# Who makes the w_lo tiles: 46 of 282 split tiles move from GpSimd to VectorE

## The chip, the cores and the metric

The kernel runs on 8 cores of one Trainium2 chip; cores 0 to 3 are one die, cores 4 to 7 the other. Each core has its own TensorE (matmul), VectorE, ScalarE, GpSimd and SyncE, which only issues loads here. The cores share no data: the sequence of 256 tokens is cut into four bands of 64, and two cores take one band, each writing one half of the output channels. The metric is the device time of the slowest core, in microseconds.

## The reference

A decoder trunk of two layers on x of 1 x 256 x 2048, all in float32. The mixer is attention in layer 0 and a pooling mixer in layer 1; a gated MLP follows each.

```python
for i in range(DEPTH):                       # DEPTH = 2
    h = rmsnorm(x, norm_mix[i])
    if i % N_MIXERS == 0:
        mix = sliding_window_attention(h, attn_w_qkv[j], attn_q_gain[j], attn_k_gain[j],
                                       attn_sinks[j], rel_bias, attn_w_o[j])
    else:
        mix = multiscale_pool_mixer(h, pool_w[j], pool_scale[j])
    x = x + mix
    h = rmsnorm(x, norm_ffn[i])
    x = x + conv_gated_mlp(h, ffn_w_up[i], ffn_conv_w[i], ffn_conv_b[i], ffn_w_down[i])
```

The MLP is where most of the time goes: `u = h @ w_up` with 2 x 5632 columns, a causal convolution of width 3 over the tokens, `silu(gate) * val`, and `@ w_down`.

## The kernel before, in words

**Tiles.** All weights come as 282 units of 512 rows by 512 columns (128 partitions x 4 x 512 float32, 1 MiB). Unit u is loaded into `raw[u % 13]` by SyncE (`load`, L297). `raw` and `w_lo` are the same memory, so a slot is free for the next load when TensorE has finished the unit (`units_done`); SyncE waits for that 13 units back. In the attention stages it also keeps at most three loads on the way (L295).

**The split.** A product of float32 is made of three products of rounded numbers. ScalarE rounds the unit into `w_hi` (`split_hi`, L418), in one of 4 slots, so it can be at most four units ahead of TensorE. Then the rest is made in place: `w_lo = raw - w_hi`. VectorE does this in `split_lo` (L596) for 236 units, GpSimd in `split_lo_pool` (L351) for the 46 in `POOL_UNITS`. TensorE waits for the unit's w_lo (`wait_split`) and multiplies (`multiply`, L856 to L858): hi x hi, hi x lo, lo x hi, four times each; in the down projection of layer 1 two products do (`multiply_both`, L866 and L867).

**Stages.** Keys and values and queries (units 0 to 19), the attention blocks with the output projection (20 to 35), MLP 0 (36 to 167), the pooling mixer (168 to 171), MLP 1 (172 to 281). An MLP runs over 11 groups f of 512 columns. Each takes four units for the gate (half 0), four for the value (half 1), and, from the fourth group on, the down units of the group three before: four in layer 0 (12 units a period), two in layer 1 (10 units a period).

**Order.** Each engine's program is written out by hand, in the order in which it runs. In an MLP `finish_up(layer, f, half, u)` goes with the half before u: VectorE splits u+2, u+3 and u+4, then does the convolution's taps of that half (L757, eight instructions), for half 1 the product with the SiLU (L765), then splits u+5 and writes g_lo (L770). ScalarE casts the same units in the same order, with the copy of the rows (L511), the first tap (L523), the SiLU (L531) and g_hi (L534) between them. `plain` does the splits of the down units. In the attention blocks `attend(u, new, old)` does the same with the softmax (L684 to L701) and the output's halves (L712, which the next block's scores, L930, wait for); its splits are u+2 to u+5.

**What GpSimd does.** Bias masks (L363) and reciprocal roots (L274 to L285) in attention, h_lo (L392), the folding of squares and reciprocal roots between the stages, and the 46 splits: the last unit of each of the five attention blocks, the fourth unit of each up half from f = 1 on (20 in MLP 0, 20 in MLP 1), and one near the end. It has two semaphores' worth of bookkeeping: `lo_split` counts VectorE's, `lo_split_pool` GpSimd's.

Of the kernel before, what the change touches and what calls it, by code (L numbers as in the profile page):

```python
# [20 lines left out]
F32 = mybir.dt.float32  # L21
F32R = mybir.dt.float32r
I32 = mybir.dt.int32
ALU = mybir.AluOpType
# [9 lines left out]
LO_SLOTS, HI_SLOTS = 13, 4  # L34

DOWN_LAG = 3
# [16 lines left out]
def build_trunk(nc, x_in, cols_in, taps_in, sink_in, table_in, onehot_in, key_mask_in, ident_in, mirror_in, stack_in,  # L53
# [12 lines left out]
    FG = FC // UNIT_K  # L66
# [14 lines left out]
    def up_unit(layer, f, half):  # L81

        return U_MLP[layer] + 2 * DG * f + DOWN_UNITS[layer] * max(f - DOWN_LAG, 0) + half * DG

    def down_unit(layer, f):

        return up_unit(layer, f + DOWN_LAG, 1) + DG if f + DOWN_LAG < FG else down_unit(layer, f - 1) + DOWN_UNITS[layer]
# [18 lines left out]


    ATTEND_BLOCKS = [(U_Q + DG * (i + 1), i if i < NKV else None, i - 1 if i else None) for i in range(NKV + 1)]
    MLP_POOL_UNITS = [[up_unit(layer, f, half) + 3 for f in range(1, FG) for half in range(2)] for layer in range(2)]
    MLP_POOL_UNITS[1].append(down_unit(1, FG - 1 - DOWN_LAG) + 4)  # L110
    POOL_UNITS = [u + 5 for u, _, _ in ATTEND_BLOCKS] + MLP_POOL_UNITS[0] + MLP_POOL_UNITS[1]


    S_WO, S_MLP0, S_POOL, S_MLP1 = range(4)
# [115 lines left out]
    with ExitStack() as ctx:  # L230
        ps = ctx.enter_context(nc.psum_tensor("ps", [P, 8, UNIT_N], F32))

        def sem(name):
            return ctx.enter_context(nc.semaphore(name))

        unit_landed = [sem(f"unit_landed{s}") for s in range(LO_SLOTS)]
        hi_split, lo_split, lo_split_pool, units_done = sem("hi_split"), sem("lo_split"), sem("lo_split_pool"), sem("units_done")
        flags_landed, folded = sem("flags_landed"), sem("folded")
        means_ready = sem("means_ready")
        x_landed = [sem(f"x_landed{n}") for n in range(DG)]  # L240
# [84 lines left out]
        def _(pool):  # L325
# [20 lines left out]
                pool.wait_ge(folded, SQ_FOLDS - k)  # L346
                nc.gpsimd.tensor_tensor(sq_start[:, :, 0:k, :], sq_start[:, :, 0:k, :], sq_start[:, :, k:2 * k, :], ALU.add).then_inc(folded, 1)

            def split_lo_pool(u):
                pool.wait_ge(hi_split, u + 1)  # L350
                nc.gpsimd.tensor_tensor(w_lo[u % LO_SLOTS][:], raw[u % LO_SLOTS][:], w_hi[:, u % HI_SLOTS].bitcast(F32), ALU.subtract).then_inc(lo_split_pool, 1)  # L351

            def load_bias(g, half):

                if g:
# [17 lines left out]
            for u, new, old in ATTEND_BLOCKS:  # L373
                if new is not None:
                    for half in range(2 if new else 0):
                        load_bias(new, half)

                    pool.wait_ge(q_summed, new + 1)
                    mean_rsqrt(pool, nc.gpsimd, [head_ssq[0:WIN]], DH, [head_mean[0:WIN, 0]], head_mean[0:WIN, 0], head_mean[0:WIN, 1],
                               head_rinv[0:WIN], q_rinv, new * POOL_RSQRT_STEPS)  # L380
                    for half in range(2):
                        mask_bias(new, half)
                split_lo_pool(u + 5)
            pool.wait_ge(o_lo, 2 * NKV)
            pool.dma_start(taps[:], taps_in).then_inc(taps_landed, 16)

            for stage in (S_WO, S_MLP0, S_POOL):
                t = WIN - STAGE_FROM[stage]
                for n in range(DG):

                    pool.wait_ge(h_hi_ready, h_step(stage, n))
                    nc.gpsimd.tensor_tensor(h_win[:, 4 * n:4 * n + 4, t:2 * t], scaled_x[:, n % 2, :, 0:t], h_win[:, 4 * n:4 * n + 4, 0:t].bitcast(F32),  # L392
                                            ALU.subtract).then_inc(h_ready, 1)
                    if n:
                        pool.wait_ge(squared, DG * (stage + 1) + n + 1)
                        if n > 1:
                            pool.wait_ge(folded, SQ_FOLDS + (DG - 1) * stage + n - 1)
                        nc.gpsimd.tensor_tensor(squares_x[:, 0:4, 0:t], squares_x[:, 0:4, 0:t], squares_x[:, 4 * n:4 * n + 4, 0:t], ALU.add).then_inc(folded, 1)

                pool.wait_ge(means_ready, stage + 1)  # L400
                mean_rsqrt(pool, nc.gpsimd, [], D, [], token_mean[0:t, 0, 0:1], token_mean[0:t, 1, 0:1], token_rstd[0:t, 0:1], rstd_ready,
                           rstd_steps(stage) - POOL_RSQRT_STEPS + 1)
                if stage == S_POOL:

                    nc.gpsimd.tensor_tensor(token_rstd[0:t, 0:1], token_rstd[0:t, 0:1], token_is_real, ALU.mult).then_inc(rstd_ready, 1)
                if stage != S_MLP0:
                    for u in MLP_POOL_UNITS[0 if stage == S_WO else 1]:
                        split_lo_pool(u)

        @block.scalar  # L410
        def _(act):
# [178 lines left out]
        @block.vector  # L590
        def _(dve):
            def split_lo(u):
                if u >= UNITS or u in POOL_UNITS:
                    return
                dve.wait_ge(hi_split, u + 1)
                nc.vector.tensor_tensor(w_lo[u % LO_SLOTS][:], raw[u % LO_SLOTS][:], w_hi[:, u % HI_SLOTS].bitcast(F32), ALU.subtract).then_inc(lo_split, 1)  # L596
# [244 lines left out]
        def _(pe):  # L841
            def wait_split(u):

                by_pool = len([p for p in POOL_UNITS if p <= u])
                if u in POOL_UNITS:
                    pe.wait_ge(lo_split_pool, by_pool)
                else:
                    pe.wait_ge(lo_split, u + 1 - by_pool)

            def multiply(u, bank, act_hl, chunk0, tokens, first, ended):  # L850

# [323 lines left out]
```

## Time and profile before

| | |
|---|---|
| median of 2 runs | 1002.01 us (998.47 to 1005.56) |
| the profiled execution: its time, its span | 1003.72 us, 1001.9 us on core 4 |
| spans of the cores | 989.7 to 993.0 us on die 0, 999.3 to 1001.9 us on die 1 |
| busy: TensorE, VectorE, ScalarE, GpSimd | 895.3, 832.7, 673.8, 348.7 us |
| weights | 297.76 MB, mean 301 GB/s over the span |
| chain of waits, by engine | VectorE 35%, TensorE 28%, ScalarE 20%, GpSimd 7% |

The profile is of one execution, on its slowest core. A matmul's length in the profile is longer than its turn, since matmuls overlap; the busy time of TensorE counts overlaps once. In groups and waits, an engine's idle time is put down to whoever released it last.

### The profile page before, as it was taken

To read this page: it belongs to the slowest core of one execution; us is meant where nothing else is said; L and a number is where in the kernel's file an instruction comes from. 1 tells how busy PE (TensorE), PEld (TensorE's weight loads), DVE (VectorE), ACT (ScalarE), POOL (GpSimd) and SP (SyncE) were. 2 spreads that over 40 slices of the span, in tenths; PEclk is the share of its full clock that TensorE was granted. 3 is DMA by queue.
4 is the path that set the end of the run, shared out by engine and by line. 5 is a ranking of instruction groups with operands and counts; after the bars stand their busy time and mean duration, and the time that the engine had idled before them with its cause. 6 is when DMAs were issued, how large, how long until landed. Compare 5 with 4: busy or idle time off the path is not lost.

```text
span 1001.9 us, 10356 instructions; the slowest of 8 cores (989.7 to 1001.9 us)
## 1 busy us (share of the span) xinstructions
PE 895.3 (89%) x3894; PEld 572.0 (57%) x3894; DVE 832.7 (83%) x841; ACT 673.8 (67%) x714; POOL 348.7 (35%) x214
## 2 busy tenths in 40 slices
PE   3797798998999999999999999789988889988887
PEld 2565566665666666665665656555555555555555
DVE  5867878886889779799899898568889898898986
ACT  5365555666776767777778676467766866867764
POOL 4468652272331311321311303543333323323231
PEclk9799988998888888999999999789999999999998
DMA  8999745798999999999999999778999999999940
GB/s 245 338 324 325 257 132 185 260 333 279 326 323 306 322 331 326 337 345 341 336 344 346 343 337 344 269 252 289 343 331 311 341 343 340 336 339 341 342 162 11
DMA packets 46514, 301.42 MB, mean 301 GB/s; under 512 B 7293, under 2 KB 9655, under 8 KB 10368
## 3 DMA queue, kind: packets, MB, share of 16 engines
q1 hardware_dynamic: 45264, 297.76, 88.6%
q0 software_dynamic: 1200, 3.00, 1.4%
q8 instruction: 31, 0.51, 0.2%
q14 instruction: 19, 0.16, 0.1%
HBM read 300.43 MB, written 0.30 MB: 300 GB/s over the span
## 4 chain that ended last, share of the span: by engine, by line
DVE 35%; PE 28%; ACT 20%; POOL 7%; issue 6%; DMA 2%; SPq 1%; ACTq 0%; POOLq 0%; DVEq 0%
DVE w_lo L596 23%; ACT w_hi L418 18%; PE ps L856 8%; PE ps L858 8%; PE ps L857 8%; DVE y_val L757 3%; DVE y_gate L757 3%; ACT u_rows L511 2%; POOL token_rstd L275 2%; DVE y_val L765 1%; DMA x_win<-in_x 1%; DMA bias_a<-bias_rows_dram 1%; DVE probs L684 1%; POOL head_mean L274 1%; POOL bias_a L363 1%
## 5 line engine op out<-in xcount | busy, mean ns | idle before, releaser
L596 DVE TENSOR_TENSOR w_lo<-raw,w_hi 128x2048 fp32r<-128x2048 f32 x236 | 664.0, 2835 | 104.1 <-ACT w_hi L418 102.0
L418 ACT CAST w_hi<-raw 128x2048 fp32r<-128x2048 f32 x282 | 528.9, 1904 | 28.2 <-PE ps L858 23.0
L351 POOL TENSOR_TENSOR w_lo<-raw,w_hi 128x2048 fp32r<-128x2048 f32 x46 | 217.5, 4729 | 482.4 <-ACT w_hi L418 482.4
L856 PE MATMUL ps<-w_hi,h_win 128*84 128x512 f32 (+2 forms) x800 | 332.1, 415 | 41.7 <-POOL w_lo L351 22.0
L857 PE MATMUL ps<-w_lo,h_win 128*84 128x512 f32 (+2 forms) x800 | 325.6, 407 | 0.0
L858 PE MATMUL ps<-w_hi,h_win 128*84 128x512 f32 (+2 forms) x800 | 324.8, 406 | 0.0
L856 PEld LDWEIGHTS ps<-w_hi,h_win 128*84 128x84 f32 (+2 forms) x800 | 121.6, 152 | 130.9 <-POOL w_lo L351 36.5
L858 PEld LDWEIGHTS ps<-w_hi,h_win 128*84 128x84 f32 (+2 forms) x800 | 121.1, 151 | 72.5 <-issue 3.6
L857 PEld LDWEIGHTS ps<-w_lo,h_win 128*84 128x84 f32 (+2 forms) x800 | 121.6, 152 | 62.6 <-issue 3.3
L856 PE MATMUL ps<-w_hi,g_hl 128*82 128x512 f32 x176 | 71.4, 406 | 2.6 <-DVE w_lo L596 2.5
L858 PE MATMUL ps<-w_hi,g_hl 128*82 128x512 f32 x176 | 70.8, 402 | 0.0
L857 PE MATMUL ps<-w_lo,g_hl 128*82 128x512 f32 x176 | 70.7, 402 | 0.0
L531 ACT ACTIVATE y_gate<-y_gate 128x328 f32<-128x328 f32 (+1 forms) x22 | 9.9, 449 | 73.2 <-DVE y_gate L757 73.2
L534 ACT CAST g_hl<-y_val 128x328 fp32r<-128x328 f32 (+1 forms) x22 | 9.6, 438 | 71.0 <-DVE y_val L765 71.0
L866 PE MATMUL ps<-w_hi,g_hl 128*128 128x512 f32 x88 | 37.6, 427 | 13.3 <-DVE w_lo L596 10.4
L392 POOL TENSOR_TENSOR h_win<-scaled_x,h_win 128x336 fp32r<-128x336 f32 (+2 forms) x12 | 20.4, 1702 | 72.5 <-ACT h_win L422 72.5
L511 ACT ACTIVATE u_rows<-ps,token_rstd 84x512 f32<-84x512 f32 (+1 forms) x44 | 29.9, 679 | 20.0 <-PE ps L858 7.2
L757 DVE SCALAR_TENSOR_TENSOR y_val<-ps,taps,y_val 128x82 f32<-128x82 f32 (+1 forms) x176 | 39.2, 283 | 0.8
L757 DVE SCALAR_TENSOR_TENSOR y_gate<-ps,taps,y_gate 128x82 f32<-128x82 f32 (+1 forms) x176 | 39.2, 283 | 0.8
L523 ACT ACTIVATE y_val<-ps,taps 128x82 f32<-128x82 f32 (+1 forms) x88 | 29.0, 410 | 15.9 <-PE ps L1015 15.9
L856 PEld LDWEIGHTS ps<-w_hi,g_hl 128*82 128x82 f32 x176 | 27.1, 154 | 19.6 <-DVE w_lo L596 4.1
L867 PE MATMUL ps<-w_lo,g_hl 128*128 128x512 f32 x88 | 36.2, 412 | 0.0
(138 smaller groups left out, 697.1 us busy)
## 6 DMA issues: line engine op xcount, KB each, us to landing
raw<-in_w_units SPq DMA_DIRECT2D x260, 1024.0 KB, 8.9
raw<-in_w_last SPq DMA_DIRECT2D x22, 1024.0 KB, 8.2
bias_a<-bias_rows_dram POOLq DMA_DIRECT2D x4, 278.2 KB, 8.0
bias_b<-bias_rows_dram POOLq DMA_DIRECT2D x4, 278.2 KB, 10.8
x_old<-in_x SPq DMA_DIRECT2D x4, 256.0 KB, 8.7
x_win<-in_x SPq DMA_DIRECT2D x4, 168.0 KB, 10.6
taps<-in_taps POOLq DMA_DIRECT2D x1, 352.0 KB, 4.8
out<-x_half SPq DMA_DIRECT2D x2, 128.0 KB, 1.7
```

What stands on the lines that cost most here:

```text
L351: nc.gpsimd.tensor_tensor(w_lo[u % LO_SLOTS][:], raw[u % LO_SLOTS][:], w_hi[:, u % HI_SLOTS].bitcast(F32), ALU.subtract).then_inc(lo_split ...
L392: nc.gpsimd.tensor_tensor(h_win[:, 4 * n:4 * n + 4, t:2 * t], scaled_x[:, n % 2, :, 0:t], h_win[:, 4 * n:4 * n + 4, 0:t].bitcast(F32), ALU ...
L418: nc.scalar.copy(w_hi[:, u % HI_SLOTS], raw[u % LO_SLOTS][:]).then_inc(hi_split, 1)
L511: nc.scalar.activation(u_rows[0:t, half, :], ps[0:t, 4 + half, :], ACT.Identity, scale=token_rstd[0:t, 0:1]).then_inc(u_rows_ready, 1)
L523: tap = nc.scalar.activation(ys[half][:, k, 0:t - 2], ps[:, 6 + half, k * t + 2:(k + 1) * t], ACT.Identity, scale=taps[:, layer, 2, chunk: ...
L596: nc.vector.tensor_tensor(w_lo[u % LO_SLOTS][:], raw[u % LO_SLOTS][:], w_hi[:, u % HI_SLOTS].bitcast(F32), ALU.subtract).then_inc(lo_split, 1)
L757: tapped = nc.vector.scalar_tensor_tensor(y[:, k, 0:t - 2], ps[:, 6 + half, k * t + tap:k * t + tap + t - 2], taps[:, layer, tap, chunk:ch ...
L856: nc.tensor.matmul(o, hi, w_hi[:, hi_at, k, :], start=(first and k == 0), stop=False)
L857: nc.tensor.matmul(o, hi, w_lo[lo_at][:, k, :], start=False, stop=False)
L858: last = nc.tensor.matmul(o, lo, w_hi[:, hi_at, k, :], start=False, stop=(ended and k == UNIT_K - 1))
L866: nc.tensor.matmul(o, act_hl[:, k, 0:rows], w_hi[:, hi_at, k, :], start=(first and k == 0), stop=False)
L867: last = nc.tensor.matmul(o, act_hl[:, k, 0:rows], w_lo[lo_at][:, k, :], start=False, stop=(ended and k == UNIT_K - 1))
```

## The change

`split_lo_pool`, the list `POOL_UNITS` and the semaphore `lo_split_pool` go. VectorE's `split_lo` no longer skips a unit, and TensorE waits for one count. No other instruction is added, removed or reordered. As eleven lines fall away ahead of it, VectorE's L596 is L585 in the changed kernel, and so on.

```diff
-    MLP_POOL_UNITS = [[up_unit(layer, f, half) + 3 for f in range(1, FG) for half in range(2)] for layer in range(2)]
-    MLP_POOL_UNITS[1].append(down_unit(1, FG - 1 - DOWN_LAG) + 4)
-    POOL_UNITS = [u + 5 for u, _, _ in ATTEND_BLOCKS] + MLP_POOL_UNITS[0] + MLP_POOL_UNITS[1]
...
-            def split_lo_pool(u):
-                pool.wait_ge(hi_split, u + 1)
-                nc.gpsimd.tensor_tensor(w_lo[u % LO_SLOTS][:], raw[u % LO_SLOTS][:], w_hi[:, u % HI_SLOTS].bitcast(F32), ALU.subtract).then_inc(lo_split_pool, 1)
...
-                split_lo_pool(u + 5)
...
-                if stage != S_MLP0:
-                    for u in MLP_POOL_UNITS[0 if stage == S_WO else 1]:
-                        split_lo_pool(u)
...
             def split_lo(u):
-                if u >= UNITS or u in POOL_UNITS:
+                if u >= UNITS:
                     return
...
             def wait_split(u):
 
-                by_pool = len([p for p in POOL_UNITS if p <= u])
-                if u in POOL_UNITS:
-                    pe.wait_ge(lo_split_pool, by_pool)
-                else:
-                    pe.wait_ge(lo_split, u + 1 - by_pool)
+                pe.wait_ge(lo_split, u + 1)
```

VectorE in one period of MLP 1, before. A row is one instruction or a run of equal ones; the number behind `w_lo` and `raw` is that of a slot (62 to 74, and 49 to 61), so slots 67 and 71 are the ones that GpSimd fills.

```order
L596 TENSOR_TENSOR w_lo_65<-raw_52,w_hi 128x2048
L596 TENSOR_TENSOR w_lo_66<-raw_53,w_hi 128x2048
L596 TENSOR_TENSOR w_lo_68<-raw_55,w_hi 128x2048
L757 SCALAR_TENSOR_TENSOR y_val<-ps,taps,y_val 128x64 x8
L765 TENSOR_TENSOR y_val<-y_val,y_gate 128x4x64
L596 TENSOR_TENSOR w_lo_69<-raw_56,w_hi 128x2048
L770 TENSOR_TENSOR g_hl_125<-y_val,g_hl_125 128x4x64
L596 TENSOR_TENSOR w_lo_70<-raw_57,w_hi 128x2048
L596 TENSOR_TENSOR w_lo_72<-raw_59,w_hi 128x2048
L757 SCALAR_TENSOR_TENSOR y_gate<-ps,taps,y_gate 128x64 x8
L596 TENSOR_TENSOR w_lo_73<-raw_60,w_hi 128x2048
```

The same engine and place in the changed kernel:

```order
L585 TENSOR_TENSOR w_lo_66<-raw_53,w_hi 128x2048
L585 TENSOR_TENSOR w_lo_67<-raw_54,w_hi 128x2048
L585 TENSOR_TENSOR w_lo_68<-raw_55,w_hi 128x2048
L746 SCALAR_TENSOR_TENSOR y_val<-ps,taps,y_val 128x64 x8
L754 TENSOR_TENSOR y_val<-y_val,y_gate 128x4x64
L585 TENSOR_TENSOR w_lo_69<-raw_56,w_hi 128x2048
L759 TENSOR_TENSOR g_hl_125<-y_val,g_hl_125 128x4x64
L585 TENSOR_TENSOR w_lo_70<-raw_57,w_hi 128x2048
L585 TENSOR_TENSOR w_lo_71<-raw_58,w_hi 128x2048
L585 TENSOR_TENSOR w_lo_72<-raw_59,w_hi 128x2048
L746 SCALAR_TENSOR_TENSOR y_gate<-ps,taps,y_gate 128x64 x8
L585 TENSOR_TENSOR w_lo_73<-raw_60,w_hi 128x2048
```

The splits of slots 67 and 71 now stand in the row, each ahead of one other split and the eight taps.

VectorE at the end of an attention block, before: one split between the copy of the probabilities and the output's low halves.

```order
L596 TENSOR_TENSOR w_lo_64<-raw_51,w_hi 128x2048
L706 COPY pt_new<-ps 84x336
L596 TENSOR_TENSOR w_lo_65<-raw_52,w_hi 128x2048
L712 TENSOR_TENSOR o_hl<-ps,o_hl 64x2x84 x4
```

And in the changed kernel:

```order
L585 TENSOR_TENSOR w_lo_64<-raw_51,w_hi 128x2048
L695 COPY pt_new<-ps 84x336
L585 TENSOR_TENSOR w_lo_65<-raw_52,w_hi 128x2048
L701 TENSOR_TENSOR o_hl<-ps,o_hl 64x2x84 x2
L585 TENSOR_TENSOR w_lo_66<-raw_53,w_hi 128x2048
```

The split that was GpSimd's now stands between the two output halves.

## Rows read from the trace of the kernel before

**Rows 1.** Spans and mean granted TensorE clock: slowest core, both dies

```profile
core 4: 1001.9 us, clock 0.939
...
die 0 (median of its cores): 991.4 us, clock 0.972
die 1 (median of its cores): 999.6 us, clock 0.939
```

**Rows 2.** Windows of core 4; stretch, length, busy times, PEclk, DMA share, GB/s

```profile
core 4: us, PE busy (x) PEld busy (x) DVE busy (x) ACT busy (x) POOL busy (x), PEclk, DMA share, GB/s
237.00:397.00 160.00, 159.16 (x631) 104.52 (x630) 135.32 (x130) 113.91 (x110) 45.88 (x10) 0.82 0.98 320
400.00:612.00 212.00, 203.84 (x901) 130.42 (x900) 187.02 (x162) 156.97 (x139) 46.13 (x10) 1.00 1.00 341
444.10:479.98 35.88, 34.43 (x154) 22.01 (x152) 31.73 (x29) 26.66 (x24) 9.23 (x3) 1.00 1.00 341
699.00:988.00 289.00, 254.39 (x1106) 149.50 (x1105) 258.98 (x253) 207.33 (x207) 92.72 (x20) 1.00 0.91 309
829.54:860.41 30.87, 27.61 (x122) 16.23 (x121) 27.85 (x26) 22.47 (x22) 9.76 (x3) 1.00 1.00 337
```

**Rows 3.** Waits in 699:988: us in total, times, longest

```profile
DVE w_lo L596 <- ACT w_hi L418: 29.5, 20, 1.9
...
PE ps L856 <- POOL w_lo L351: 12.9, 12, 1.1
...
PE ps L866 <- DVE w_lo L596: 9.8, 9, 1.2
PE ps L856 <- DVE w_lo L596: 8.5, 18, 0.7
```

**Rows 4.** Waits in 400:612

```profile
PE ps L856 <- POOL w_lo L351: 5.6, 5, 1.1
...
PE ps L856 <- DVE w_lo L596: 2.5, 5, 1.0
```

**Rows 5.** The two splits' lines: duration in ns, min/median/max

```profile
L351 POOL TENSOR_TENSOR w_lo<-raw,w_hi x46: 4524/4606/6759, 80.1 to 981.5; 128x2048 fp32r<-128x2048 f32 x46
...
L596 DVE TENSOR_TENSOR w_lo<-raw,w_hi x236: 2276/2285/8181, 14.4 to 991.5; 128x2048 fp32r<-128x2048 f32 x118
```

**Rows 6.** The page's groups; busy us, mean ns, idle us before and releaser

```profile
L596 DVE TENSOR_TENSOR w_lo<-raw,w_hi 128x2048 fp32r<-128x2048 f32 x236 | 664.0, 2835 | 104.1 <-ACT w_hi L418 102.0
...
L351 POOL TENSOR_TENSOR w_lo<-raw,w_hi 128x2048 fp32r<-128x2048 f32 x46 | 217.5, 4729 | 482.4 <-ACT w_hi L418 482.4
```

**Rows 7.** Timelines of VectorE, GpSimd, ScalarE in one MLP 1 period: start, us

```profile
829.54 5.54 DVE L596 TENSOR_TENSOR w_lo<-raw,w_hi 128x2048 fp32r<-128x2048 f32 x1 [1.10 <-ACT w_hi L418]
835.00 1.74 DVE L757 SCALAR_TENSOR_TENSOR y_val<-ps,taps,y_val 128x64 f32<-128x64 f32 x8
...
843.67 4.99 DVE L596 TENSOR_TENSOR w_lo<-raw,w_hi 128x2048 fp32r<-128x2048 f32 x1 [1.73 <-ACT w_hi L418]
...
827.78 5.15 POOL L351 TENSOR_TENSOR w_lo<-raw,w_hi 128x2048 fp32r<-128x2048 f32 x1 [12.13 <-ACT w_hi L418]
841.91 4.61 POOL L351 TENSOR_TENSOR w_lo<-raw,w_hi 128x2048 fp32r<-128x2048 f32 x1 [8.98 <-ACT w_hi L418]
...
825.81 3.70 ACT L418 CAST w_hi<-raw 128x2048 fp32r<-128x2048 f32 x2
```

**Rows 8.** Loads of line L297, issue to landing, in 840:940, then in 560:605

```profile
DMA to landing us min/median/max: 7.0/8.7/10.3
...
DMA to landing us min/median/max: 14.8/15.6/16.1
```

**Rows 9.** Timelines at the end: SyncE's last two issues, ScalarE's last two casts

```profile
953.36 3.36 SPq L297 DMA_DIRECT2D raw<-in_w_last  x2
...
986.66 3.70 ACT L418 CAST w_hi<-raw 128x2048 fp32r<-128x2048 f32 x2
```

**Rows 10.** Attention: waits in 60:240, and one row of VectorE's timeline

```profile
PE ps L930 <- DVE o_hl L712: 5.0, 3, 3.0
...
PEld ps L856 <- POOL w_lo L351: 3.5, 1, 3.5
...
79.90 4.78 DVE L689 TENSOR_SCALAR neg_max<-row_max 84x4 f32<-84x4 f32 x1
```

More of the change, by code:

```diff
@@ L236, in build_trunk @@
         unit_landed = [sem(f"unit_landed{s}") for s in range(LO_SLOTS)]
-        hi_split, lo_split, lo_split_pool, units_done = sem("hi_split"), sem("lo_split"), sem("lo_split_pool"), sem("units_done")
+        hi_split, lo_split, units_done = sem("hi_split"), sem("lo_split"), sem("units_done")
         flags_landed, folded = sem("flags_landed"), sem("folded")
```

## The prediction

> **What bounds the kernel now.** I read the spans of the cores first [rows 1]: the slowest core, 4, takes 1001.9 us and die 0 991.4 us, at a mean granted clock of 0.972 against about 0.94. The windows [rows 2] say why: on core 4 the stretch 237:397 ran at 0.82 of the clock with TensorE busy 159.16 of 160 us. TensorE alone bounds that stretch, and a faster split gives nothing there. (The two levels of the clock are 1.2 and 2.4 GHz; 0.82 is a mean over the stretch.)
>
> From 400 us on the clock is at full speed, and in no stretch is one engine full. In 400:612 (the rest of MLP 0) TensorE idles 8.2 of 212 us, in 699:988 (nearly all of MLP 1) 34.6 of 289 us [rows 2]. The waits tell for whom: TensorE waits for w_lo tiles. In MLP 1 these are 12.9 us for GpSimd's, 9.8 us for VectorE's ahead of a down tile and 8.5 us for VectorE's ahead of an up tile, 31.2 us in all [rows 3]; in MLP 0 5.6 us and 2.5 us, 8.1 us in all [rows 4]. So the chain from w_hi to w_lo is late, just enough to hold TensorE up.
>
> Why it is late shows in the lengths [rows 5]: VectorE's split takes 2.285 us in the median and 8.181 at most, the mean is 2.835 us [rows 6]. The long ones stand beside a split on GpSimd [rows 7]: GpSimd works from 827.78 to 832.93, VectorE's split starts at 829.54 and ends at 835.08, 2.15 us after GpSimd's end. The next pair: GpSimd 841.91 to 846.52, VectorE 843.67 to 848.66, 2.14 us after it. A VectorE split that meets one of GpSimd's does its whole work after it. 46 splits of 4.73 us on GpSimd are thus not beside VectorE's work but in its way.
>
> The Trainium skill ("SBUF — State Buffer", section "SBUF: two separate sides") describes this: GpSimd and a VectorE operation with two SBUF inputs share a port pair as an exclusive lock, which the one that starts first keeps for its whole instruction. The trace agrees, to the 2.15 us above. The Trainium skill ("Perfetto Trace Analysis", section "Optimizing Scalar/DVE Operations") advises to offload a saturated VectorE, though it doubts that GpSimd is of use for that; without the lock this advice would speak against the change, and the third rival below has the price.
>
> Last the DMA. It is busy 98 to 100% of each stretch inside an MLP and, where the clock is full, moves 337 to 341 GB/s [rows 2], with a landing 8.7 us after its issue as with one 15.6 us after it [rows 8]. More transfers in flight bring no more bytes, so I read 341 GB/s as its ceiling here: 1.0486 MB in 3.08 us, 30.8 us for the ten tiles of an MLP 1 period, which takes 30.87 us (829.54:860.41, [rows 2]). It doesn't bound the kernel yet, since the loads run ahead: the last two are issued from 953.36 to 956.7, land about 8.7 us later, near 965, and ScalarE's last cast begins at about 988.5 [rows 9]. The lead is 23 us, and it is what a faster pipeline can use up.
>
> **The change part by part.** It removes 46 splits from GpSimd (217.5 us, [rows 6]) and adds 46 to VectorE, 46 x 2.285 = 105 us. It also frees VectorE's splits from their blocking: 236 x (2.835 - 2.285) = 130 us. VectorE's total falls by 25 us although it does all 282. For one MLP 1 period [rows 2, 7]: 27.85 us busy, less the blocked 5.54 and 4.99, plus four of 2.285, is 26.5 us, beside TensorE's 27.61. For one MLP 0 period (444.10:479.98) 31.73 holds two blocked splits too; at MLP 1's lengths that is 31.73 - 10.5 + 9.1 = 30.3 us, beside TensorE's 34.43 [rows 2]. VectorE bounds neither.
>
> The order on VectorE changes at the fourth tile of each up half (u + 3): its split is put ahead of that of u + 4 and of the taps. Behind it on VectorE wait the taps and SiLU's product, and ScalarE's casts of g behind these. Before, the fourth tile's hi is there by 827.7 and the fifth's by 829.5 (ScalarE's pair 825.81 + 3.70, [rows 7]). Now VectorE does the fourth from 827.7 to 830.0 and the fifth to 832.2, and the taps begin at 832.2, not at 835.00: 2.8 us earlier. At the other place (841.9) the fifth's hi is there by 843.6, both are done by about 846.4, not 848.66: 2.3 us. Per period that is some 5 us of slack in the chain, against 31.2 / 9.4 periods = 3.3 us of TensorE's waits. The semaphore wait of TensorE becomes one count, and costs nothing: the splits of VectorE are in unit order, so no tile waits for a later one. GpSimd's other work isn't moved; SP's and POOL's queues issue the same DMAs in the same order.
>
> The sum, by stage:
> - Attention (60 to 240 us), five splits. GpSimd's split of the first block comes behind its bias masks; TensorE waits 3.5 us for it, VectorE's 4-element neg_max takes 4.78 us beside it, and the scores wait 5.0 us for o_lo, which stands behind a blocked split [rows 10]. Bounds: 0, if GpSimd's bias masks now meet more of VectorE's splits and give it all back, and 3.5 + 5.0 = 8.5. I take 6, nearer the waits, as most of the chain there (reciprocal root on GpSimd, softmax) is untouched.
> - MLP 0 at the lower clock: 0 (TensorE idles 0.84 of 160 us).
> - MLP 0 from 400 us: 8 of the waits of 8.1 us. The lead must bear it: 13 slots of 2.99 us are 38.9 us, less 15.6 to land, less at most 4 tiles (12 us) between cast and release, leaves 11 us. It does, barely; bounds 4 and 8.2.
> - MLP 1: the pipeline would give up to 31.2 us, but the loads can't go faster than 30.8 us a period. The gain is the lead that is used up: 23 less some 3 us that a landed tile needs to stay ahead, 20 us. Bounds: 12 (half of the present waits turn out to be others) and 31 (the ceiling isn't one).
> - The stretch between the MLPs and the tail: 0.
>
> 6 + 8 + 20 = 34 us, from the profiled execution's span of 1001.9 to 968. That execution's own time, 1003.72, is 1.7 us above the median of the two runs shown (1002.01), so the forecast against the median is 968 as well: 1002.0 - 34 = 968.0.
>
> **Rivals.**
> 1. DMA is no ceiling yet. For it: landings of 8.7 us with three tiles in flight are a queue that SP's waits for free slots set; against it, 15.6 us in flight brought no more than 341 GB/s. Then MLP 1 gives 31 instead of 20: 957. Chance 0.15. The skill ("HBM Reference", section "Specifications (TRN2)") puts a core's share at about 358 GB/s with both cores of a pair streaming; by an estimate from that figure a tile takes 2.93 us, and the time would be this rival's.
> 2. The chain's next wait takes the place of the removed one. VectorE still runs taps, product and two splits in one row, TensorE waits for them, and only GpSimd's own share of the waits goes: 12.9 + 5.6 + 3.5 = 22 us less a few given back, 18 to 22: 982. For it: 9.8 us of the waits are before the down tiles, which follow the taps. Against: these taps start late because of a blocked split. Chance 0.16.
> 3. No lock: the long splits are long for a reason that stays, such as TensorE or DMA traffic at those moments. Then VectorE gets 46 x 2.285 = 105 us more with nothing back: a period of MLP 1 needs 27.85 + 4.57 = 32.4 us against 30.87, one of MLP 0 31.73 + 4.57 = 36.3 against 35.88. Over 9.4 and 10 periods that is 14 + 4 us, with the waits for ScalarE (29.5 us in MLP 1, [rows 3]) no longer overlapping up to 25 us more: 1020 to 1045, slower. It decides if lone splits stay above some 3 us. Against it speak the ends in [rows 7], 2.15 us after GpSimd's. Chance 0.03.
> 4. The clock: the granted clock fell on die 1 just behind the start of MLP 0's dense stretch, and a denser TensorE could see it fall for longer. The stretch at 0.82 took TensorE 159 us for 631 matmuls (0.252 us each) against 0.226 at full clock (203.84 / 901): 0.026 us, so a further 160 us of it costs some 18 us: 986. Chance 0.06.
>
> **How the numbers follow.** My forecast has 0.60; rivals 1 to 4 have 0.15, 0.16, 0.03 and 0.06. The range runs from 952 (every upper bound, 8.5 + 8.2 + 31 = 48 us, and 2 for the scatter of a run) to 985 (rival 2 with its 982 and a little over it, most of rival 4 outside). About 0.08 is left out above and 0.05 below. Faster by over 2% means below 982: the forecast, rival 1, and nearly half of rivals 2 and 4 together, 0.84. Within 2%: 0.13. Slower: 0.03. Two per cent is about what a measurement of this kernel tells from no change.
>
> **What would show it.** In the profile after, VectorE's split has a mean within 0.05 us of 2.285 outside the attention stage and a maximum of some 3 us beside GpSimd's remaining work; if it stays at 2.8, rival 3 is true. VectorE's busy time falls to about 808 us. TensorE's waits for w_lo nearly vanish in 400:612. In MLP 1 the period starts at about 28 us and lengthens to about 30.8, ScalarE begins to wait for raw tiles that haven't landed, and the time to landing grows above 20 us: this is the step on the lead. If ScalarE never waits for a load and the period stays at 28 us, rival 1 holds; if TensorE's waits for VectorE remain near 18 us with the lead unused, rival 2. The forecast is wrong in its size if the lead is used up in MLP 0 already, and in its sign only by rival 3.

## The result, and the profile after

The changed kernel takes 954.79 us (median of 11 runs, 948.19 to 1002.08), the one before 1001.03 us (median of 10 runs beside it). The ratio is 0.952, with an interval of 0.948 to 0.956: 46 to 48 us are gone where 34 were forecast. The time is inside the forecast's range of 952 to 985, near its low end. The ratio leaves out executions in which the cores of one die ran slower at a lower clock, such as the one of 1002.08 us.

The spans of the profiled execution, the slowest core and both dies, to be laid beside [rows 1]:

```profile
core 4: 951.5 us, clock 0.940
...
die 0 (median of its cores): 939.0 us, clock 0.978
die 1 (median of its cores): 945.3 us, clock 0.958
```

The same core is the slowest, at the same clock (0.939 before), so the two profiles can be compared stage by stage. The page's parts: busy time of each engine, the queue of the loads with its share of the 16 engines' span, the chain that ended last, the costliest group, and the loads with their time from issue to landing.

```profile
PE 882.3 (93%) x3894; PEld 572.4 (60%) x3894; DVE 808.5 (85%) x887; ACT 682.5 (72%) x714; POOL 136.6 (14%) x168
...
q1 hardware_dynamic: 45264, 297.76, 93.4%
...
PE 64%; DMA 12%; DVE 11%; POOL 7%; ACT 3%; issue 2%; SPq 1%; POOLq 0%; ACTq 0%; DVEq 0%
...
L585 DVE TENSOR_TENSOR w_lo<-raw,w_hi 128x2048 fp32r<-128x2048 f32 x282 | 645.4, 2310 | 75.4 <-ACT w_hi L407 73.5
...
raw<-in_w_units SPq DMA_DIRECT2D x260, 1024.0 KB, 11.5
raw<-in_w_last SPq DMA_DIRECT2D x22, 1024.0 KB, 31.8
```

VectorE makes all 282 splits in 645.4 us, where 236 of them took 664.0 before [rows 6]: 2.310 us each, not 2.835. Its busy time is 808.5 us (forecast: 808). VectorE has left first place in the chain (35% to 11%), and DMA, which was not among the chain's four largest, holds 12%. The queue of the loads shows the whole change in one product. Its line before was

```profile
q1 hardware_dynamic: 45264, 297.76, 88.6%
```

A share of 88.6% of 1001.9 us is 887.7 us of work; now it is 93.4% of 951.5 us, 888.7 us. The work is the same, and the time in which the load queue does nothing fell from 114 to 63 us. That is 51 us, the whole difference of the spans (50.4).

Windows of core 4: the stretch at the lower clock, most of the rest of MLP 0, one period late in MLP 0, one period early and one late in MLP 1. Columns as in [rows 2]. The bounds of the periods are starts of ScalarE's copies of rows (below).

```profile
232.00:389.00 157.00, 157.00 (x626) 104.34 (x625) 133.80 (x139) 114.32 (x108) 0.00 (x0) 0.81 0.99 327
392.00:612.00 220.00, 217.27 (x986) 142.28 (x983) 199.82 (x185) 170.81 (x154) 15.06 (x8) 1.00 1.00 341
...
393.18:426.99 33.81, 33.81 (x153) 22.23 (x152) 31.47 (x31) 26.99 (x25) 0.00 (x0) 1.00 1.00 341
712.12:738.59 26.47, 26.47 (x122) 16.62 (x121) 26.31 (x30) 22.97 (x23) 0.00 (x0) 1.00 1.00 348
852.72:884.44 31.72, 27.65 (x120) 16.15 (x120) 26.58 (x30) 22.87 (x23) 0.00 (x0) 1.00 1.00 344
```

An MLP 0 period fell from 35.88 to 33.81 us, and TensorE is busy in all of it. An MLP 1 period is 26.47 us early in that stage, with TensorE full and VectorE at 26.31; late in it the same ten tiles take 31.72 us, TensorE is busy 27.65 and no compute engine is full. The two together are the second half of the story, a pipeline that first runs faster than the loads can follow and then is held by them.

Where along the run the time was won can be read off one line of ScalarE, which stands once per half of a group or once per output block: its copies of rows. First the kernel before (start in us, length), then the changed one, at the same places of the program: end of attention, MLP 0 at the return of the full clock, end of MLP 0, and in MLP 1 the 1st, 7th, 9th, 13th and 22nd copy, and the end.

```profile
206.92 0.56 ACT L538 COPY acc_rows<-ps 84x512 f32<-84x512 f32 x1
405.64 0.69 ACT L511 ACTIVATE u_rows<-ps,token_rstd 84x512 f32<-84x512 f32 x1 [0.80 <-PE ps L858]
621.44 0.57 ACT L538 COPY acc_rows<-ps 82x512 f32<-82x512 f32 x1
670.08 0.68 ACT L511 ACTIVATE u_rows<-ps,token_rstd 66x512 f32<-66x512 f32 x1 [5.66 <-POOL token_rstd L405]
746.72 0.67 ACT L511 ACTIVATE u_rows<-ps,token_rstd 66x512 f32<-66x512 f32 x1
777.58 0.68 ACT L511 ACTIVATE u_rows<-ps,token_rstd 66x512 f32<-66x512 f32 x1
839.36 0.67 ACT L511 ACTIVATE u_rows<-ps,token_rstd 66x512 f32<-66x512 f32 x1
974.15 0.67 ACT L511 ACTIVATE u_rows<-ps,token_rstd 66x512 f32<-66x512 f32 x1
997.54 0.59 ACT L538 COPY acc_rows<-ps 128x512 f32<-128x512 f32 x1 [1.27 <-PE ps L867]
```

```profile
195.24 0.57 ACT L527 COPY acc_rows<-ps 84x512 f32<-84x512 f32 x1
393.18 0.68 ACT L500 ACTIVATE u_rows<-ps,token_rstd 84x512 f32<-84x512 f32 x1 [0.78 <-PE ps L843]
598.26 0.57 ACT L527 COPY acc_rows<-ps 82x512 f32<-82x512 f32 x1
646.82 0.68 ACT L500 ACTIVATE u_rows<-ps,token_rstd 66x512 f32<-66x512 f32 x1 [5.38 <-POOL token_rstd L397]
712.12 0.68 ACT L500 ACTIVATE u_rows<-ps,token_rstd 66x512 f32<-66x512 f32 x1
738.59 0.68 ACT L500 ACTIVATE u_rows<-ps,token_rstd 66x512 f32<-66x512 f32 x1
791.61 0.67 ACT L500 ACTIVATE u_rows<-ps,token_rstd 66x512 f32<-66x512 f32 x1
925.63 0.67 ACT L500 ACTIVATE u_rows<-ps,token_rstd 66x512 f32<-66x512 f32 x1
946.81 0.58 ACT L527 COPY acc_rows<-ps 128x512 f32<-128x512 f32 x1 [1.55 <-PE ps L852]
```

Row by row the changed kernel is ahead by 11.7, 12.5, 23.2, 23.3, 34.6, 39.0, 47.8, 48.5 and 50.7 us. From 791.61 on hardly anything more is won (0.7 us) until the last 20 us. So core 4 won 11.7 us in attention, 0.8 at the lower clock, 10.7 in the rest of MLP 0, 0.1 between the MLPs, 25.2 in MLP 1 up to its last copy of rows, and 2.2 in the tail.

The waits of 680:940 (us in total, times, longest), the stretch that answers to [rows 3], say what holds MLP 1 now:

```profile
ACT w_hi L407 <- DMA raw<-in_w_units: 18.9, 18, 1.9
...
PE ps L851 <- DVE w_lo L585: 7.9, 6, 2.3
PE ps L841 <- DVE w_lo L585: 7.5, 11, 1.4
ACT w_hi L407 <- DMA raw<-in_w_last: 6.8, 7, 1.8
```

ScalarE waits 25.7 us for tiles that haven't landed. TensorE's 15.4 us for VectorE's w_lo I read as those same waits, two engines on: in 712:739, where ScalarE still waits for no tile, TensorE waits for nothing. The end shows it most plainly. ScalarE's last casts (start, length, and in brackets the idle time ahead and its releaser) against [rows 9]:

```profile
935.32 1.90 ACT L407 CAST w_hi<-raw 128x2048 fp32r<-128x2048 f32 x1 [1.82 <-DMA raw<-in_w_last]
...
937.86 1.90 ACT L407 CAST w_hi<-raw 128x2048 fp32r<-128x2048 f32 x1 [0.33 <-DMA raw<-in_w_last]
940.26 1.91 ACT L407 CAST w_hi<-raw 128x2048 fp32r<-128x2048 f32 x1 [0.51 <-DMA raw<-in_w_last]
```

Before, the last tile had lain there for 23 us when its cast began. Now each of the last three is cast in the moment it lands. The time from issue to landing grows as the lead shrinks, since slots now come free faster than the queue fills them, and each load stands behind more others; SyncE's loads issued in 840:940:

```profile
DMA to landing us min/median/max: 31.8/33.2/33.8
```

That was 8.7 us [rows 8]. In 640:700, at the start of MLP 1, it is 10.1 us: most of the lead was there again after the pooling mixer.

### The profile page after: what moved, and what is told of

It reads as the page before. It is cut to its first block, busy times and chain, and to the rows that moved or that the text cites. A ratio compares the mean times of both kernels' runs of the same rounds, so it can differ in the third digit from the quotient of the medians.

```text
span 951.5 us, 10356 instructions; the slowest of 8 cores (931.6 to 951.5 us)
## 1 busy us (share of the span) xinstructions
PE 882.3 (93%) x3894; PEld 572.4 (60%) x3894; DVE 808.5 (85%) x887; ACT 682.5 (72%) x714; POOL 136.6 (14%) x168
## 3 DMA queue, kind: packets, MB, share of 16 engines
q1 hardware_dynamic: 45264, 297.76, 93.4%
## 4 chain that ended last, share of the span: by engine, by line
PE 64%; DMA 12%; DVE 11%; POOL 7%; ACT 3%; issue 2%; SPq 1%; POOLq 0%; ACTq 0%; DVEq 0%
PE ps L841 19%; PE ps L842 19%; PE ps L843 19%; DMA raw<-in_w_last 6%; DVE w_lo L585 5%; DMA raw<-in_w_units 4%; ACT w_hi L407 2%; POOL token_rstd L272 2%; PE ps L851 1%; PE ps L1000 1%; DMA x_win<-in_x 1%; PE ps L852 1%; DMA bias_a<-bias_rows_dram 1%; POOL bias_a L356 1%; DVE probs L673 1%
## 5 line engine op out<-in xcount | busy, mean ns | idle before, releaser
L585 DVE TENSOR_TENSOR w_lo<-raw,w_hi 128x2048 fp32r<-128x2048 f32 x282 | 645.4, 2310 | 75.4 <-ACT w_hi L407 73.5
L407 ACT CAST w_hi<-raw 128x2048 fp32r<-128x2048 f32 x282 | 534.4, 1906 | 78.9 <-PE ps L843 46.1
L500 ACT ACTIVATE u_rows<-ps,token_rstd 84x512 f32<-84x512 f32 (+1 forms) x44 | 29.9, 680 | 23.2 <-PE ps L843 10.8
L512 ACT ACTIVATE y_gate<-ps,taps 128x82 f32<-128x82 f32 (+1 forms) x88 | 29.0, 410 | 18.7 <-PE ps L1000 18.7
L841 PEld LDWEIGHTS ps<-w_hi,g_hl 128*82 128x82 f32 x176 | 27.2, 155 | 15.2 <-issue 0.8
L843 PEld LDWEIGHTS ps<-w_hi,g_hl 128*82 128x82 f32 x176 | 27.2, 155 | 14.8
L842 PEld LDWEIGHTS ps<-w_lo,g_hl 128*82 128x82 f32 x176 | 27.2, 155 | 14.5
## 6 DMA issues: line engine op xcount, KB each, us to landing
raw<-in_w_units SPq DMA_DIRECT2D x260, 1024.0 KB, 11.5
```

The source lines that it names most:

```text
L407: nc.scalar.copy(w_hi[:, u % HI_SLOTS], raw[u % LO_SLOTS][:]).then_inc(hi_split, 1)
L500: nc.scalar.activation(u_rows[0:t, half, :], ps[0:t, 4 + half, :], ACT.Identity, scale=token_rstd[0:t, 0:1]).then_inc(u_rows_ready, 1)
L512: tap = nc.scalar.activation(ys[half][:, k, 0:t - 2], ps[:, 6 + half, k * t + 2:(k + 1) * t], ACT.Identity, scale=taps[:, layer, 2, chunk: ...
L841: nc.tensor.matmul(o, hi, w_hi[:, hi_at, k, :], start=(first and k == 0), stop=False)
L842: nc.tensor.matmul(o, hi, w_lo[lo_at][:, k, :], start=False, stop=False)
L843: last = nc.tensor.matmul(o, lo, w_hi[:, hi_at, k, :], start=False, stop=(ended and k == UNIT_K - 1))
```

## The experiments

**One stage at a time.** Three kernels give VectorE the splits of one stage alone. They are the kernel before with these edits:

```diff
-    POOL_UNITS = [u + 5 for u, _, _ in ATTEND_BLOCKS] + MLP_POOL_UNITS[0] + MLP_POOL_UNITS[1]
+    POOL_UNITS = MLP_POOL_UNITS[0] + MLP_POOL_UNITS[1]
...
-                split_lo_pool(u + 5)
```

is e1 (attention alone),

```diff
+    MLP_POOL_UNITS[0] = []
```

is e2 (MLP 0 alone), and

```diff
-    MLP_POOL_UNITS[1].append(down_unit(1, FG - 1 - DOWN_LAG) + 4)
+    MLP_POOL_UNITS[1] = []
```

is e3 (MLP 1 alone).

> Of the 46 splits only the five of the attention blocks go to VectorE; GpSimd keeps the 41 of the MLPs. My theory (blocked splits; what is gained early stays gained as the loads have a lead of 20 us or more there): the gain at the end of attention, 11 us on core 4 between the traces of before and after, reaches the end in full, 990 us or 0.989. Rival (the lead is one account that all stages draw on, and the later stages give the gain back): the loads are at their ceiling later anyway, and less than 4 us reach the end, 0.996 or more. My term on record was 6 us, which would be 0.994.

> Only the 20 splits of MLP 0 go to VectorE. My theory: on the slowest die, whose clock is lower in the first 160 us of MLP 0, 11 to 12 us (3 of them at the lower clock, 8 to 9 after it), 990 us or 0.988. Rival (the lower clock leaves nothing, the term on record of 8 us): 0.992. Rival (the loads can't follow): under 3 us, 0.997.

> Only the 21 splits of MLP 1 go to VectorE. Theory of a ceiling of the loads near 3.1 us a tile and a lead of 24 us that is used up: 24 to 27 us, 975 us or 0.974, ScalarE's casts right behind the landings at the end, loads landing some 30 us after their issue. Rival (no ceiling, every wait of TensorE for w_lo goes): 31 us, 0.969, with a lead left. If the parts add up to the whole, the three ratios of this call take 11 + 12 + 26 = 49 us off 1001, which the change as a whole does (0.952).

Measured, each against 996.87 us: 988.21 (ratio 0.991, 0.988 to 0.994), 985.0 (0.989, 0.985 to 0.992) and 973.15 (0.974, 0.970 to 0.978). By the ratios that is 9, 11.5 and 26 us, 46.5 in all, and their product is 0.954: the three gains add up to the whole. e1 and e2 are each a change of under 2%, but their intervals lie clear of 1. e1 also decides against its rival: most of what attention gives reaches the end (9 us, where 11 were expected). In e3 the two waits of ScalarE for loads in 690:960 are there too:

```profile
ACT w_hi L418 <- DMA raw<-in_w_units: 18.5, 22, 1.8
...
ACT w_hi L418 <- DMA raw<-in_w_last: 9.0, 11, 1.5
```

So the loads hold MLP 1 at its end even when attention and MLP 0 gained nothing. The lead is used up by MLP 1's own pace, and what the stages ahead gain is passed on whole, because it brings the loads forward too.

**What is it that blocks?** The long splits of [rows 7] could come from GpSimd's work as such, from its reads, or from something else at that time. Three kernels leave all 282 splits with VectorE and let GpSimd do a piece of idle work at the 41 places in the MLPs where its splits stood: the changed kernel with

```diff
+            def beside(u):
+                pool.wait_ge(hi_split, u + 1)
...
+                nc.gpsimd.tensor_tensor(scratch[:].rearrange("p (a b) -> p a b", a=32), scratch[:].rearrange("p (a b) -> p a b", a=32), taps[:, 0, 0, 0:64].unsqueeze(1).broadcast_to([P, 32, 64]), ALU.subtract).then_inc(beside_done, 1)
...
+                if stage != S_MLP0:
+                    for u in BESIDE_UNITS[0 if stage == S_WO else 1]:
+                        beside(u)
```

This is e4. In e5 and e6 the operation is instead:

```diff
+                nc.gpsimd.tensor_scalar(scratch[:], scratch[:], 0.5, None, ALU.mult).then_inc(beside_done, 1)
```

```diff
+                nc.gpsimd.memset(scratch[:], 0.0).then_inc(beside_done, 1)
```

Nobody reads `scratch` but these operations themselves, and no other engine waits for them.

> The changed kernel, and GpSimd does a tensor_tensor of 128 x 2048 float32 on scratch memory, with two operands in SBUF, at the 41 places in the MLPs where it made a w_lo tile. Nobody waits for its result; the outputs are unchanged. Theory of blocking: VectorE's split that meets it waits for its end, the mean of the split goes from 2.31 back to 2.75 or more, and since VectorE now does all splits too, most of the 38 us that the MLPs gained go: 985 to 1000 us, 0.985 to 1.0. Rival (it was the 4.7 us that GpSimd's own tile was late, not VectorE's blocking): nobody waits for GpSimd any more, so it stays at 0.952 to 0.96.

> As the run with two inputs beside, but GpSimd's operation is a tensor_scalar with one operand in SBUF, in place. Theory: a reading operation of GpSimd blocks VectorE's two-input split for its whole length, whatever it reads, so the loss is that length (an open size, 2 to 5 us each) by 41 places; with 2 us each it is 5 to 20 us lost against 0.952. Rival: one input uses another way, and there is no loss, 0.952.

> As the runs beside, but GpSimd's operation is a memset of 128 x 2048 float32, which reads nothing. If only reading blocks: VectorE's split keeps its mean of 2.31 us and the time is 0.952. If any access of SBUF by GpSimd blocks: splits that meet it become longer by what is left of the memset (some 2 us), 0.955 to 0.97.

Measured against 996.55 us: e4 1081.83 (ratio 1.083, 1.078 to 1.088), e5 1035.07 (1.038, 1.035 to 1.042), e6 953.97 (0.956, 0.952 to 0.961). Two reads, one read, no read: 8% slower than before, 4% slower, and as fast as the changed kernel. VectorE's splits from 232 us on (busy us, mean ns, then idle time), in e4, e5 and e6:

```profile
L605 DVE TENSOR_TENSOR w_lo<-raw,w_hi 128x2048 fp32r<-128x2048 f32 x235 | 705.5, 3045 | 18.6 <-ACT w_hi L427 16.3
```

```profile
L605 DVE TENSOR_TENSOR w_lo<-raw,w_hi 128x2048 fp32r<-128x2048 f32 x236 | 667.1, 2870 | 18.0 <-ACT w_hi L427 15.7
```

```profile
L605 DVE TENSOR_TENSOR w_lo<-raw,w_hi 128x2048 fp32r<-128x2048 f32 x235 | 533.3, 2291 | 66.1 <-ACT w_hi L427 63.9
```

Work on GpSimd that nobody waits for costs 128 us in e4 against e6, and 81 us in e5. With the memset the mean is 2.291 us. This kills the third rival: the long splits are long because GpSimd reads SBUF beside them. A memset is activity and writes without reads, and a split right beside one keeps its length; but it is the shortest of the three operations, 1.81 us. One such place in e6:

```profile
444.70 2.29 DVE L605 TENSOR_TENSOR w_lo<-raw,w_hi 128x2048 fp32r<-128x2048 f32 x1 [0.54 <-ACT w_hi L427]
...
444.73 1.81 POOL L360 MEMSET scratch<- 128x2048 f32 x1 [20.47 <-ACT w_hi L427]
```

The kind of the effect was expected, its size was not. I had expected 0.985 to 1.0 for e4 and a loss of 5 to 20 us for e5. By the means, VectorE's splits take 177 us more in e4 than in e6, 4.3 us for each of the 41 operations, and 137 us more in e5, 3.3 us each. VectorE does all 282 splits as well, and so it sets the time: in 800:900 it is busy 99.48 of 100 us in e4 and 99.46 in e5. The granted clock of e4's profiled execution is lower on all cores (0.938 to 0.949, in e6 0.973 to 0.976); whether some of the 128 us is due to that, no run separates. Nor does a run separate how much of the 47 us came from VectorE's held-up splits and how much from GpSimd's own tiles being late (4.6 us instead of 2.3).

The Trainium skill ("SBUF — State Buffer", section "SBUF: two separate sides") says that a two-input operation of VectorE contends for the shared pair only with a GpSimd operation that reads SBUF; by that rule the trace agrees on all three, the memset included.

The timelines show the blocking in both directions. e4, GpSimd and then VectorE (start, length):

```profile
456.08 6.76 POOL L360 TENSOR_TENSOR scratch<-scratch,taps 128x2048 f32<-128x2048 f32 x1 [17.77 <-ACT w_hi L427]
...
456.04 8.95 DVE L605 TENSOR_TENSOR w_lo<-raw,w_hi 128x2048 fp32r<-128x2048 f32 x2 [0.34 <-ACT w_hi L427]
```

The shortest such operation takes 4.547 us; this one took 6.76, and the median is 6.743. VectorE had begun a split 0.04 us earlier, GpSimd sat that out (to about 458.3) and then worked to 462.84. VectorE's second split of the pair ends at 464.99, 2.15 us after GpSimd, as in [rows 7]. VectorE's two splits take 8.95 us and not 4.57, and GpSimd's operation 2.2 us more than its shortest. e5:

```profile
345.10 7.47 POOL L360 TENSOR_SCALAR scratch<-scratch 128x2048 f32<-128x2048 f32 x1 [7.54 <-ACT w_hi L427]
...
342.85 10.13 DVE L605 TENSOR_TENSOR w_lo<-raw,w_hi 128x2048 fp32r<-128x2048 f32 x3
```

Here one split begins at 345.1, as GpSimd's operation does, and passes ahead of it in 2.29 us; the next begins at 347.3 and takes 5.73 us. It ends at 352.98, only 0.4 us after GpSimd's recorded end of 352.57, although it has 2.3 us of work to do: it began that work while GpSimd was on record as busy.

**Do the loads bind?** Two kernels leave out every fourth load from MLP 0 on, as their expectations say, one on the changed kernel (e7), one on that of before (e8):

```diff
+    def skipped(u):
+        return u >= U_MLP0 and u % 4 == 1
...
             def load(u):
+                if skipped(u):
+                    return
```

> The changed kernel without every fourth load in the MLPs and the pooling mixer (units from 36 on with u % 4 == 1): those units are split again from what their slot holds, so that ScalarE, VectorE and TensorE do the same work on 61 fewer loads, and the output is another. Theory of the ceiling: MLP 1 is then bound by TensorE at about 27.8 us a period instead of 30.8 once the lead is gone; core 4 gets 10 to 14 us faster, about 940 us, 0.94. Rival (the loads only follow the pipeline, its own chain ends at 30.8): no change, 0.952.

> The kernel before with the edit of the run with fewer loads: units from 36 on with u % 4 == 1 aren't loaded, their slot is split again, all other work stays and the output is another. Theory (before the change the loads ran ahead and bound nothing but the cores' slots): no change, 0.99 to 1.0. Rival (a part of the time before was already the loads', by which blocking and loads would share the gain): 0.98 or less. Against the same edit on the changed kernel (0.924) this also tells what the change is worth with the ceiling lifted: some 75 us instead of 47.

e8 takes 998.04 us against 997.59 (1.001, 0.999 to 1.002): before, the loads bound nothing that can be measured. e7 takes 919.71 us against 996.55 (0.924, 0.921 to 0.927), 34 us less than e6 of the same chip: after, they bind. e7's windows of MLP 0 and MLP 1:

```profile
392.00:580.00 188.00, 187.70 (x844) 122.79 (x843) 172.30 (x161) 147.66 (x133) 2.77 (x2) 1.00 0.80 278
650.00:900.00 250.00, 249.01 (x1131) 155.32 (x1130) 245.19 (x267) 215.92 (x213) 0.00 (x0) 1.00 0.80 273
```

With the load queue busy 80% of the time TensorE is busy in 249.01 of 250 us and VectorE in 245.19. Its full periods of MLP 1 are all 26.5 us long (843.29 to 869.80 is one), as the first ones of the changed kernel are. The expectation's size missed by some 17 us (0.94 against 0.924). It had reckoned with MLP 1 alone, on a core with the lower clock. The slowest cores of e6 and e7, both without it, tell the stages apart. From the first copy of rows to the last, MLP 1 falls from 280.8 us (640.83 to 921.65 in e6) to 262.2 (630.42 to 892.57 in e7), 19 us. MLP 0, to its last output block, falls from 373.3 us (218.63 to 591.97) to 362.3 (219.29 to 581.55), 11 us. So on a core at full clock the loads bind in the late part of MLP 0 too: ScalarE waits 35.8 us for them in 230:600 of e6.

**Is there more in attention?** GpSimd still adds the bias masks there, with two reads, and makes the reciprocal roots. Its first mask takes 9.05 us after the change, 1.97 where it is alone. e9 moves the masks to VectorE, e11 the roots, e10 both; after_again is the changed kernel beside e9 and e10.

The masks' edit:

```diff
-                    for half in range(2):
-                        mask_bias(new, half)
...
+                    nc.vector.tensor_tensor(bias_ab[half][0:WIN], bias_ab[half][0:WIN],
+                                            key_mask[0:WIN, :].unsqueeze(1).broadcast_to([WIN, 4, KEYS]), ALU.add).then_inc(bias_ready, 1)
```

and the roots' edit:

```diff
-                    mean_rsqrt(pool, nc.gpsimd, [head_ssq[0:WIN]], DH, [head_mean[0:WIN, 0]], head_mean[0:WIN, 0], head_mean[0:WIN, 1],
-                               head_rinv[0:WIN], q_rinv, new * POOL_RSQRT_STEPS)
...
+                    dve.wait_ge(q_summed, new + 1)
+                    mean_rsqrt(dve, nc.vector, [head_ssq[0:WIN]], DH, [head_mean[0:WIN, 0]], head_mean[0:WIN, 0], head_mean[0:WIN, 1],
+                               head_rinv[0:WIN], q_rinv, new * RSQRT_STEPS)
```

> The changed kernel once more, on the chip of the two runs below, to compare them with: 0.952.

> The changed kernel, and the eight bias masks of the attention blocks (two operands in SBUF, on GpSimd) go to VectorE too, just ahead of the reduction that reads them. In the changed kernel GpSimd's first mask takes 9.06 us on core 4, behind VectorE's splits, and the scores wait for it. Theory (blocking works in both directions; a gain in attention reaches the end since the loads' idle time lies there): 4 to 8 us, 0.944 to 0.948. Rival (VectorE's own chain in attention takes back what the masks cost it, 8 x 1 us): 0.950 to 0.955.

> As the run with the masks on VectorE, and the reciprocal roots of the queries go to VectorE too (11 small operations a block at about 0.16 us, against 2.4 us for GpSimd's first and 0.2 for each further one, for which VectorE waits 10.3 us in four blocks). Theory: a further 2 to 6 us, about 0.942. Rival (each small operation waits for the one before it, and VectorE is held for as long as it waited): no further gain.

> The changed kernel with the reciprocal roots of the queries on VectorE and the masks left on GpSimd: which of the two edits of the run before gave its 9 us. If the roots did it alone: 0.952 to 0.956 against 0.9616 of the changed kernel beside it. If the masks help once GpSimd has the roots no longer (it then has only them to do, beside VectorE's splits): 0.957 to 0.962 here.

Against 997.59 us: after_again 958.64 (0.962, 0.959 to 0.965), e9 958.32 (0.960, 0.955 to 0.965), e10 950.0 (0.952, 0.949 to 0.956). e9 shows no gain, where 4 to 8 us were expected: moving the masks alone is worth nothing that can be measured. e10 gains 8.6 us, more than the 2 to 6 expected, with its interval clear of the changed kernel's on the same chip, and is the fastest kernel of its session that does all of the work. e11, on another chip against 998.25 us: 956.57 (0.957, 0.954 to 0.960). That is the lower edge of what was expected if both edits are needed, its interval reaches into what was expected of the roots alone (0.952 to 0.956), and the changed kernel was not run beside it. Whether the roots alone bring e10's gain, or only both edits together, stays open.

The changed kernel itself measured 0.952 in one session and 0.962 in another, with intervals that don't touch (0.948 to 0.956, and 0.959 to 0.965). Chips or sessions differ by 1%, more than the intervals say, and only kernels of one session are compared to less than that here.

## Why the prediction was right, and where its terms were off

**VectorE's blocking (right).** The mean of all splits is 2.310 us, and VectorE's busy time is 808.5 us, as worked out. The lock was inferred from two ends 2.15 us late; e4 to e6 show it by experiment. The maximum is off: I named some 3 us, and the line's durations (ns, min/median/max) are

```profile
L585 DVE TENSOR_TENSOR w_lo<-raw,w_hi x282: 2273/2288/4271, 14.2 to 942.3; 128x2048 fp32r<-128x2048 f32 x141
```

The long ones left are few: over all 282 the mean is 22 ns above the median. One reading was off too: I gave MLP 0's two blocked splits MLP 1's lengths, 10.5 us, but in 444.10:479.98 they take 4.57 and 5.00. So VectorE is busy 31.47 us in a period there and not 30.3, still below TensorE.

**The limit by the loads (right in kind).** The period starts short and lengthens: the four from 791.61 to 914.89 average 30.8 us, the figure of the forecast. ScalarE waits for tiles, landings exceed 20 us, and e7 against e8 shows loads that bind after and not before. The rate held too: 341 GB/s in 392:612, 344 to 348 in single periods.

**The size, 34 forecast and 46 to 48 measured,** came from three terms, all taken too small. That the time still lies inside the range is in part luck: the 50.4 us between the two profiled executions are more than all upper bounds together (47.7), and the first two terms broke their bounds while the third stayed under its own.

- *Attention, 6 taken, bounds 0 to 8.5.* e1 measured 9 us, core 4's trace shows 11.7, above the upper bound. That bound was the sum of two waits of TensorE. In 60:240 the waits of [rows 10] were for GpSimd's split and for o_lo; the mirror's and the queries' waits (5.2 and 4.0 us before) shrank as well, to 4.4 and 2.6, so the blocked splits had held up more of VectorE's chain than those two. Cores differ: the end of attention moved from 203.29 to 202.30 on core 3 and from 205.12 to 187.97 on core 2. Why they differ so, no run shows.
- *MLP 0 at full clock, 8 taken, bounds 4 to 8.2.* The trace shows 10.7 us, and 0.8 at the lower clock; e2 measured 11.5. The bound was TensorE's waits for w_lo, 8.1 us. But the period fell by 2.07 us, and waits of 8.1 us over 212 us are 1.4 us a period.
- *MLP 1, 20 taken.* 25.2 us on core 4 up to the last copy of rows, 2.2 more behind it, where I had put 0, and 26 in e3. The 3 us kept back for tiles to stay ahead weren't needed: the casts follow the landings directly, so the whole lead of 23 us went. Some 2 us are the loads' own: the last tile lands near 940.3, where by the prediction's estimate it landed near 965, and the stages ahead of MLP 1 account for 23.3 of these 25 us. Some 2 us more lie behind the last cast: from its start to the last copy it is 6.6 us, and was 9.0.

One mistake is behind the first two, and shows in MLP 1's early periods too: **the ceiling on what the pipeline can give was TensorE's waits.** I took 3.3 us for a period of MLP 1, from TensorE's 27.61 busy of 30.87. It fell by 4.4, to 26.47 us, *below* the 27.61. TensorE's busy time over a period with waits isn't a floor: the same 122 matmuls were on record as busy for 27.61 us before and for 26.47 after. The other number of the same paragraph, VectorE's 26.5 us, was met to 0.2 (26.31 busy of 26.47). There both engines are full, as in e7, and which of them sets the 26.47 us no run tells.

**The rivals.** The first gave 957, closer than the forecast, by a mechanism that was not there: it wanted loads that go faster than 341 GB/s and ScalarE never waiting, and ScalarE waits 25.7 us. Its number was near because its 31 us for MLP 1 was also too small for the mechanism: without the loads' limit the kernel is at 920 (e7), not 957. The second (982) is out by the time, and TensorE's waits for VectorE are absent in 712:739, where no tile is late. The third is out by the mean of 2.310 us, and by e4 to e6. The fourth is out: the stretch at 0.81 lasted from about 232 to 389 us, as long as before (237 to 397), though TensorE was denser; in e6's profile no die shows it (0.974 and 0.976).

The Trainium skill ("HBM Reference", section "Specifications (TRN2)") puts a core's share at about 358 GB/s. By the estimate from that figure, 2.93 us a tile, a period limited by loads would take 29.3 us; the trace has 30.8 us on average and 31.72 us at most, and its windows at full clock show 336 to 348 GB/s. The measurement decides: plan with 340 here.

**The sign that I had named for a wrong size** was whether the lead would be used up in MLP 0 already. On core 4 it nearly was: landings take 26.7 us in 560:605, where they took 15.6. On the cores without the lower clock it was used up: on core 0 ScalarE waits 33.0 us in 29 places in 230:612 for loads. So this step of the prediction ("the lead must bear it ... it does, barely") failed on those cores, and e6 and e7 show the 11 us that the loads cost there. It didn't lower the gain: core 0 ends its last copy 50.4 us earlier (987.22 to 936.81), core 4 50.7. And what attention gives is passed on there too. On cores 0 to 3 it gave 7.9, 10.0, 17.2 and 1.0 us, the whole run gained 50.4, 53.5, 61.8 and 45.0, and the difference is 42.5 to 44.6 us on each (39.0 on core 4). The stretch of the pooling mixer let the loads run ahead again (26.7 us to landing ahead of it, 10.1 after it, on core 4).

## What to carry to other kernels

Before giving GpSimd a share of VectorE's elementwise work, look at the lengths of VectorE's instructions beside it: if its two-input ones come in two lengths, the offload is serial work at half the speed, and taking it back was worth 5% here, although VectorE got 46 more instructions to do. To size a gain that ends at the loads, multiply the load queue's share by the span before: what is left (114 us) is all that a faster pipeline can win, and the wait of the last cast behind the last landing (23 us) is what it can win beyond what moves the loads themselves. Don't take TensorE's busy time in a period with waits as the floor of that period.

## What the runs showed of the hardware

- The blocking runs both ways: GpSimd's operation waits for VectorE's running split (6.76 us instead of 4.55), then VectorE for GpSimd's. 41 idle operations of GpSimd lengthen VectorE's splits by 4.3 us each and the kernel by 128 us in e4, 3.1 us each.
- A one-input operation on GpSimd gives the way free before its recorded end: VectorE's split ends 0.4 us after it in e5, 2.15 us after it with two inputs. Over all 41 it costs VectorE 3.3 us each, though the shortest is on record with 5.37 us. It waits for VectorE as well: in e5 it starts at 345.10, and the split that begins with it passes ahead. The Trainium skill ("SBUF — State Buffer", section "SBUF: two separate sides") has the pair held for the whole instruction; for two inputs the trace agrees, for one input its recorded ends do not, which may lie in the record as well as in the lock.
- A memset on GpSimd beside VectorE (1.81 us) costs VectorE nothing: 2.291 us a split.
- More loads in flight move no more bytes: 341 GB/s in 393:427 with 9.3 us from issue to landing (three tiles in flight, at 3.08 us a tile), 336 GB/s in 680:940, where a landing takes up to 33 us (eleven tiles).
